# w_ada's later products: from TensorE bursts among the projection cells to running products on VectorE

## What was changed

The bursts and turn_rows go, and with them the copy of rows by ScalarE. Up to three units form a group (22 groups). For each group VectorE multiplies 128 rows of w_ada at a time with the condition's column and adds to a running product in PSUM, for both conditions, 16 steps a group, four operations a load; the last one writes to SBUF. TensorE then adds over the partitions with products one column wide against ones (turn_sums), laid behind cell 13 of a projection tile. The operations lie at set spots of both layers' mLSTM and of the first layer's MLA input and output stages, none in GDN. The numerator and denominator of mLSTM move to column 256 of their banks, and the sum for ckv moves from wb to wa. The DMA scratch size is set to 4096. A load holds two steps of up to 384 columns and is issued behind a stream half, once the load two before it is used up. The diff is cut to its core.

```diff
+MOD_UNITS = 3
+MOD_W = MOD_UNITS * P
+MOD_KS = 2
+MOD_PAIRS = KT // MOD_KS
+MOD_OPS = 2 * MOD_KS
+MOD_SLOTS = 2
...
+def mod_groups():
+    first = [(0, 2 * KT + c) for c in range(KT)] + [(1, c) for c in range(2 * KT)]
+    second = [(1, 2 * KT + c) for c in range(KT)]
+    groups = [first[i:i + 3] for i in range(0, 48, 3)]
+    for size in (3, 3, 3, 3, 2, 2):
+        groups.append(second[:size])
+        second = second[size:]
+    assert not second
+    return groups
+MOD_GROUPS = mod_groups()
+MLSTM_SPOTS = (4, 1, 1, 1, 1, 1, 3)
+IN_SPOTS = (5, 4, 3, 4, 4, 4, 4, 4)
+OUT_SPOTS = (4,) * 12 + (0,) * 4
...
+MOD_AT = [at + (4 * i) // 11 for at, count in MOD_SPOTS.values() for i in range(count)]
...
+        mod_w = sb("mod_weights", [P, MOD_SLOTS, MOD_KS, MOD_W])
+        mod_sum = sb("mod_sums", [P, 2, MOD_W])
...
+        mod_acc = dict(mlstm=[wa[:, TOK:TOK + MOD_W], wb[:, TOK:TOK + MOD_W]])
+        mod_acc["in"] = mod_acc["out"] = [wb[:, 0:MOD_W], wb[:, 512:512 + MOD_W]]
...
             behind = {}
-            for i in range(len(BURSTS)):
-                n, k, _, _ = BURSTS[max(i - FILL_SLOTS, 0)]
-                behind.setdefault(n + k // CELLS + RAW_SLOTS, []).append(i)
+            for i in range(len(MOD_AT)):
+                at = MOD_AT[i - MOD_SLOTS] + 3 if i >= MOD_SLOTS else MOD_AT[0] - 6
+                behind.setdefault(at, []).append(i)
             for n in range(RAW_SLOTS, DEPTH * STREAM_HALVES):
                 stream(n)
                 for i in behind.get(n, ()):
-                    if i < FILL_SLOTS:
-                        sp.wait_ge(fill_ready, 1)
+                    if i < MOD_SLOTS:
+                        sp.wait_ge(mod_ready, 1)
                     else:
-                        sp.wait_ge(fill_free[i % FILL_SLOTS], i // FILL_SLOTS)
-                    sp.dma_start(fill[:, i % FILL_SLOTS, :, :].rearrange("p c n -> p (c n)"),
-                                 io["w_fill"][i, :, :]).then_inc(fill_full[i % FILL_SLOTS], 16)
+                        sp.wait_ge(mod_step, (i - MOD_SLOTS + 1) * MOD_OPS)
+                    w = len(MOD_GROUPS[i // MOD_PAIRS]) * P
+                    sp.dma_start(mod_w[:, i % MOD_SLOTS, :, 0:w], io["w_mod"][i, :, :, 0:w]).then_inc(mod_full[i % MOD_SLOTS], 16)
...
-            def burst(bank, i):
-                _, _, a, quad = BURSTS[i]
-                s = i % FILL_SLOTS
-                pe.wait_ge(fill_full[s], (i // FILL_SLOTS + 1) * 16)
-                for g in range(ROW_GROUPS):
-                    last = mm(bank[g * COND_W:(g + 1) * COND_W, a, HALF:HALF + P], cond[:, quad * ROW_GROUPS + g, :],
-                              fill[:, s, g, :], start=False, stop=(quad == QUADS - 1), skip_group_check=True)
-                last.then_inc(fill_free[s], 1)
-            def turn_rows(bank, tile):
-                pe.wait_ge(fill_taken, fill_taken_by(tile - 2))
-                for a in range(len(turned_in(tile))):
-                    mm(bank[:, a, HALF + P:HALF + P + 2], fill_rows[:, a, :], select,
-                       start=False, stop=True, skip_group_check=True)
+            def sums_left(*spot):
+                at, count = MOD_FIRST[spot], MOD_SPOTS[spot][1]
+                pe.wait_ge(mod_step, (at + count) * MOD_OPS)
+            def turn_sums(bank, tile):
+                if tile not in MOD_TURNS:
+                    return
+                g = MOD_TURNS[tile]
+                pe.wait_ge(mod_step, (g + 1) * MOD_PAIRS * MOD_OPS)
+                if g:
+                    pe.wait_ge(mod_taken, mod_taken_by(tile))
+                for j in range(len(MOD_GROUPS[g])):
+                    for c in range(2):
+                        for q in range(ROW_GROUPS):
+                            at = j * P + q * BLOCK
+                            last = mm(bank[q * BLOCK:(q + 1) * BLOCK, 0, HALF + 2 * j + c:HALF + 2 * j + c + 1],
+                                      mod_sum[:, c, at:at + BLOCK], ones[:, 0:1], start=False, stop=True, skip_group_check=True)
+                last.then_inc(mod_turned, 1)
...
-                        if (tile, k) in BURST_AT:
-                            burst(pj[j % 2], BURST_AT[tile, k])
                         if k == SELECT_AT:
-                            turn_rows(pj[j % 2], tile)
+                            turn_sums(pj[j % 2], tile)
...
                     ahead.cells(16)
                     B.wait("act", "q taken")
+                    sums_left(l, "mlstm", h, 0)
                     B.did(transposed(wa, xt(5)), "k turned")
                     B.did(transposed(wb, xt(6)), "v turned")
...
+            def take_mod(bank, tile):
+                if tile not in MOD_TURNS:
+                    return
+                for j, (layer, at) in enumerate(MOD_GROUPS[MOD_TURNS[tile]]):
+                    to = at + (KT if layer and at >= 2 * KT else 0)
+                    A(mod[:, to, :], bank[:, 0, HALF + 2 * j:HALF + 2 * j + 2], ACT.Identity,
+                      bias=bada[:, layer, at:at + 1]).then_inc(mod_taken, 1)
...
-                tile = n + 2 * j
-                for a, (layer, at) in enumerate(turned_in(tile)):
-                    to = at + (KT if layer and at >= 2 * KT else 0)
-                    A(mod[:, to, :], pj[j % 2][:, a, HALF + P:HALF + P + 2], ACT.Identity,
-                      bias=bada[:, layer, at:at + 1]).then_inc(fill_taken, 1)
-                if tile in FILL:
-                    n = len(FILL[tile])
-                    A(fill_rows[:, 0:n, :], pj[j % 2][:, 0:n, HALF:HALF + P], ACT.Copy).then_inc(fill_taken, 1)
+                take_mod(pj[j % 2], n + 2 * j)
...
+            def mod_steps(*spot):
+                if spot not in MOD_SPOTS:
+                    return
+                for i in range(MOD_FIRST[spot], MOD_FIRST[spot] + MOD_SPOTS[spot][1]):
+                    g, s = i // MOD_PAIRS, i % MOD_SLOTS
+                    w = len(MOD_GROUPS[g]) * P
+                    dve.wait_ge(mod_full[s], (i // MOD_SLOTS + 1) * 16)
+                    for j in range(MOD_KS):
+                        k = (i % MOD_PAIRS) * MOD_KS + j
+                        if k == KT - 1 and g:
+                            dve.wait_ge(mod_turned, g)
+                        for c in range(2):
+                            done = i * MOD_OPS + j * 2 + c
+                            if done >= 2:
+                                dve.wait_ge(mod_step, done - 1)
+                            acc, src = mod_acc[spot[1]][c][:, 0:w], mod_w[:, s, j, 0:w]
+                            to = mod_sum[:, c, 0:w] if k == KT - 1 else acc
+                            if k == 0:
+                                ins = ts(to, src, cond[:, k, c:c + 1], None, ALU.mult)
+                            else:
+                                ins = stt(to, src, cond[:, k, c:c + 1], acc, ALU.mult, ALU.add)
+                            ins.then_inc(mod_step, 1)
...
+                    mod_steps(l, "mlstm", h, 0)
...
+                        if n < TILES - 1:
+                            mod_steps(l, "mlstm", h, 1 + n)
                     B.did(V.memset(cst[:, 2:3], 0.0), "h whole")
+                    mod_steps(l, "mlstm", h, TILES)
+                    mod_steps(l, "mlstm", h, TILES + 1)
...
+                    mod_steps(l, "in", 0, j - 5)
...
+                        mod_steps(l, "out", 0, 2 * f + j)
```

More of the change, by code:

```diff
@@ L40 @@
 STATE_W = P + 2
+NUM_AT = 256
 SM_SCALE = float((128 + 64) ** -0.5)
@@ L55 @@
 BLOCKS_W = 640 // ROW_GROUPS
-QUADS = KT // ROW_GROUPS
-FILL_SLOTS = 2
 HEADS_OF_VALUES = 4
@@ L65 @@
 RAW_SLOTS = 2
[L68 to L87, removed]
@@ new lines, with mod_spots @@
+MOD_GROUPS = mod_groups()
+MLSTM_SPOTS = (4, 1, 1, 1, 1, 1, 3)
+IN_SPOTS = (5, 4, 3, 4, 4, 4, 4, 4)
+OUT_SPOTS = (4,) * 12 + (0,) * 4
+def mod_spots():
+    spots = {}
+    for l in range(DEPTH):
+        heads = l * STREAM_HALVES + STREAM["gates"] + STREAM["gdn"] + 10
+        inner = l * STREAM_HALVES + STREAM["gates"] + STREAM["gdn"] + STREAM["mlstm"]
+        outer = (l + 1) * STREAM_HALVES - STREAM["out"]
+        for h in range(H_C):
+            for i, count in enumerate(MLSTM_SPOTS):
+                at = 0 if i == 0 else (28 + 7 * i) // CELLS
+                spots[l, "mlstm", h, i] = (heads + 10 * h + at, count)
+        if l == 0:
+            for i, count in enumerate(IN_SPOTS):
+                spots[l, "in", 0, i] = (inner + 10 + 2 * i + (2 if i > 1 else 0), count)
+            for i, count in enumerate(OUT_SPOTS):
+                spots[l, "out", 0, i] = (outer + 2 + 2 * i, count)
+    return spots
@@ new lines, with mod_turns @@
+MOD_SPOTS = mod_spots()
+MOD_FIRST = dict(zip(MOD_SPOTS, itertools.accumulate([0] + [c for _, c in MOD_SPOTS.values()])))
+MOD_AT = [at + (4 * i) // 11 for at, count in MOD_SPOTS.values() for i in range(count)]
+assert len(MOD_AT) == MOD_PAIRS * len(MOD_GROUPS)
+def mod_turns():
+    tiles = []
+    for l in range(DEPTH):
+        base = l * STREAM_HALVES
+        heads = base + STREAM["gates"] + STREAM["gdn"] + 10
```

(72 more changed lines are left out.)

## The computation

```python
def _modulate(x, c, p):                  # cut to its products
    shift, scale, gate = split(silu(c) @ p['w_ada'] + p['b_ada'], 3)
    return rmsnorm(x, p['g_pre']) * (1 + scale) + shift, gate

for l in range(DEPTH):                                   # DEPTH = 2
    xp, st = _context_layer(xp, c_ctx, p)                # condition c_ctx
    xs = _latent_layer(xs, c, cache_l, p, ang_row, ang_col)   # condition c
    # in each: y = concatenate([out_a, out_b, out_c]) @ p['w_out']
    #          x = x + gate * _rmsnorm(y, p['g_post'])
```

## Baseline

| | before |
|---|---|
| median of three runs | 3283.55 us (3278.14 to 3288.89) |
| span of the profiled execution | 3284.9 us |
| TensorE matmul busy | 3094.5 us, 94% |
| VectorE busy | 1221.6 us, 37% |
| ScalarE busy | 831.4 us, 25% |
| GpSimd busy | 2047.1 us, 62% |
| mean granted TensorE clock | 0.984 |
| loads of w_ada's burst weights | 256 of 256 KB |

### Profiler output for the unedited kernel

How to read it: one execution, slowest core, us unless ns; L and a number is a source line. 1 busy time by engine, 2 the same in 40 slices (tenths; PEclk the granted TensorE clock), 3 DMA queues, 4 the chain that set the end, 5 groups by cost and what they waited for, 6 DMA issues and landing times. The chain is left out here.

```text
span 3284.9 us, 64747 instructions
## 1 busy us (share of the span) xinstructions
PE 3094.5 (94%) x27490; PEld 2791.5 (85%) x27490; DVE 1221.6 (37%) x2462; ACT 831.4 (25%) x1714; POOL 2047.1 (62%) x2491
## 2 busy tenths in 40 slices
PE   6899999999999999999997999999999999999996
PEld 1488888889999997879986888888999999787996
DVE  1255545532322113442117446655333312345112
ACT  1423433411111213331006324432111122233000
POOL 3273534446666887446877735544777888643886
PEclk9999999999999999999998999999999999999998
DMA  8533433424444221112223322321333222111322
GB/s 327 194 117 91 141 101 105 136 67 126 129 133 134 77 71 65 34 46 102 76 68 116 116 73 82 107 88 58 78 88 87 84 74 73 52 39 38 114 78 113
DMA packets 122034, 319.93 MB, mean 97 GB/s; under 512 B 18256, under 2 KB 27600, under 8 KB 120592
## 3 DMA queue, kind: packets, MB, share of 16 engines
q1 hardware_dynamic: 91008, 263.38, 25.3%
q10 hardware_dynamic: 30736, 52.40, 4.8%
HBM read 302.65 MB, written 13.08 MB: 96 GB/s over the span
## 5 line engine op out<-in xcount | busy, mean ns | idle before, releaser
L501 POOL TENSOR_SCALAR w_hi<-raw 128x256 fp32r<-128x256 f32 x1216 | 1050.8, 889 | 1171.6 <-PE projection L603 676.9
L508 POOL TENSOR_TENSOR w_lo<-raw,w_hi 128x256 fp32r<-128x256 f32 x1232 | 946.3, 799 | 6.3 <-ACT w_hi L1121 6.3
L601 PE MATMUL projection<-h_hi,w_hi 128*128 128x320 f32 x2304 | 763.8, 332 | 7.5 <-ACTq L1349 4.0
L603 PE MATMUL projection<-h_hi,w_lo 128*128 128x320 f32 x2304 | 715.0, 310 | 0.4 <-issue 0.3
L602 PE MATMUL projection<-h_lo,w_hi 128*128 128x320 f32 x2304 | 714.1, 310 | 0.5 <-issue 0.5
L548 PE MATMUL projection<-h_hi,w_hi 128*128 128x320 f32 x1984 | 616.3, 311 | 13.6 <-POOLq L513 11.4
L549 PE MATMUL projection<-h_lo,w_hi 128*128 128x320 f32 x1984 | 613.8, 309 | 0.0
L550 PE MATMUL projection<-h_hi,w_lo 128*128 128x320 f32 x1984 | 613.6, 309 | 0.0
L601 PEld LDWEIGHTS projection<-h_hi,w_hi 128*128 128x128 f32 x2304 | 435.9, 189 | 48.3 <-issue 41.8
L602 PEld LDWEIGHTS projection<-h_lo,w_hi 128*128 128x128 f32 x2304 | 436.6, 189 | 0.7 <-issue 0.7
L603 PEld LDWEIGHTS projection<-h_hi,w_lo 128*128 128x128 f32 x2304 | 434.8, 189 | 0.9 <-issue 0.9
(11 more groups left out here) (400 smaller groups left out, 4317.6 us busy)
## 6 DMA issues: line engine op xcount, KB each, us to landing
raw<-in_w_stream SPq DMA_DIRECT2D x308, 512.0 KB, 3.3
fill<-in_w_fill SPq DMA_DIRECT2D x256, 256.0 KB, 2.7
work<-in_w_ada SPq DMA_DIRECT2D x64, 512.0 KB, 4.9
work<-rows ACTq DMA_DIRECT2D x32, 320.0 KB, 4.0
xo<-rows ACTq DMA_DIRECT2D x32, 320.0 KB, 5.0
xo<-in_x ACTq DMA_DIRECT2D x1, 5120.0 KB, 16.9
work<-in_x ACTq DMA_DIRECT2D x16, 320.0 KB, 5.1
x_kept<-xo ACTq DMA_DIRECT2D x4, 1280.0 KB, 4.5
```

Source lines behind the costliest of these rows:

```text
L501: nc.gpsimd.tensor_scalar(w_hi[:, s, cs, :], raw[:, s, cs, :], 1.0, None, ALU.mult).then_inc(split_part, 1)
L508: nc.gpsimd.tensor_tensor(w_lo[:, s, cs, :], raw[:, s, cs, :], w_hi[:, s, cs, :].bitcast(F32), ALU.subtract).then_inc(split_part, 1)
L601: mm(o, w_hi[:, half, c, :], h_hi[:, k, hs], start=(k == 0), stop=False)
L603: last = mm(o, w_lo[:, half, c, :], h_hi[:, k, hs], start=False, stop=(k == KT - 1))
```

## Measured

Change in run time: -1.4%.

The changed kernel took 3235.61 us (median of four runs, 3229.69 to 3239.13) beside 3280.85 us before (median of four runs, one more than in the table of before): ratio 0.9855, 95% interval 0.984 to 0.987, about 47 us faster by the ratio. The forecast was 3172 us, 112 us faster: the direction came, less than half of the size. At the 2% that parts faster from same, the change counts as same, which had been given 0.02.

The account below looks back on a forecast made before the run. The prediction took TensorE to bound the kernel, its matmuls busy 94% of the span. Sum: 3283.5 - 102 (GDN) - 44 (first mLSTM) + 22 (sums) + 12 (side effects) = 3171.5 us; predicted 3172 us, range 3140 to 3215.

Parts of the forecast that it names:

- I charge 12 us: Whole kernel: 12 us added because GpSimd's split nearly equals TensorE's time a half and stream loads queue behind waits for VectorE.
- fits idle time: VectorE's 704 new operations, 320 us, fit its idle time: 5.4 us before each mLSTM state step, which gets four.
- GDN's nine tenths: In GDN, bursts and turned rows of 46 units cost 113 us; nine tenths, 102 us, were kept as gain.
- a burst's price in mLSTM: First mLSTM: a burst costs TensorE 0.56 us; removing 18 units with their turned rows gains 44 us.
- TensorE's sums: TensorE's 22 groups of one-column products, 1,024 passes, cost an estimated 1 us a group, 22 us.
- Operations of VectorE: VectorE's 704 new operations of up to 384 columns take an estimated 0.45 us each, 320 us.

## Review

### Why the prediction was wrong

The prediction took 146 us of gain (102 in GDN, 44 in the first mLSTM), 22 us for TensorE's new sums and 12 for side effects of loads and GpSimd: 112 us faster. Measured were 47. Experiments weigh the three terms one by one: with all of these products left out the kernel was 117 us faster than before (ratio 0.9643), where 146 had been taken; with sums and VectorE's operations, but on two loads of weights that stay on the chip, 16 of them were gone (0.9694), where 22 had been taken; the loads of the changed kernel took another 53 (0.9855), where 12 had been taken.

- **The main cause, and the step that failed: "I charge 12 us" for loads and GpSimd; it was 53.** The argument that VectorE's work "fits idle time" compared amounts (5.4 us idle before an mLSTM state step, four operations) and not dates, and it looked at the wrong spots: the state steps take 5 of a head's 12 loads, while TensorE's waits in mLSTM stand at the transposes, behind a spot of four loads and 16 operations, and at the sums. A load is issued behind a stream half (8 cells of the main weights), once the load two before it is used up, and SyncE can issue that half only when GpSimd has freed its slot. VectorE so stood 243.7 us waiting for loads, finished its spots late, and TensorE waited 37.4 us for it: at mLSTM's transposes (17.8 us), at the sums (8.1) and at the output steps (11.5). Behind the waits comes the clock: the records put 50 us of the four stages with new work (both mLSTM, the first layer's MLA input and output) at 1.2 GHz, and 17 where the loads stay on the chip. Half of the 33 us is 17; with the 37 that makes 54, and these stages took 51.0 us longer. The waits are measured; the clock's part is reckoned from its records. The Trainium skill, TensorE: Matmul & The Clock Gate, section on HAM oscillation, tells of a kernel in which each wait for data between tiles drops the clock, so that the next tile starts at the lower one. The traces here agree in kind, though not for every stop: full clock before a stop of 2.0 us, 0.92 on average in the 20 us behind it, and no half clock behind stops of 1.5, 1.8 and 1.9 us in the same stage.
- **It isn't the loads alone.** With all loads as they are but 14 of 16 of VectorE's steps cut to 16 columns the kernel was 46 us faster than the changed one (0.9713), although VectorE then waited for loads 351 us. What counts is when the last load's work ends: its arrival and the arithmetic behind it against the work that TensorE still has in front of it. With each load one stream half earlier in the queue and everything else the same, 28 us came back (0.9768): TensorE's waits for this work were gone, and in one stage (MLA input and MLA of the first layer) the main stream was held up, for 15 us more than in the changed kernel.
- **A second step that failed: GDN's nine tenths were too many.** Predicted 102 us of 113; measured 57.5 + 20.6 = 78 us with the products left out. The step argued from VectorE's waits for TensorE, 0.9 us each in the mean, that TensorE was always the late one. It looked at one engine and at a mean: with the bursts gone TensorE's stops in GDN, added up from the list of waits, rise from 26 to 35 us in layer 0 and from 23 to 35 in layer 1, which is 21 of the 35 us missing, and the largest rise is in a stop on ScalarE, which squares q there: 11.8 us in each layer, where it had been nothing in the first and 1.8 in the second. The other 14 us stay open. The rows for layer 0 stand under this list. With the bursts put back as TensorE work alone into the kernel that leaves the products out, the cover shows again: a unit (four bursts, 2.2 us) cost 0.7 us in GDN at one a tile and 1.4 at two, but 2.1 in mLSTM. Before, the bursts had cost more (20.6 us against 10.8 at one a tile, 57.5 against 41.2 at two). Of these 26 us the turned rows, 0.23 us each, are 11; the clock could be about 8 (27 us of the two stages at 1.2 GHz before, 10 with bursts put back); the rest, loads and copies perhaps, stays open.
- **Held:** a burst's price in mLSTM (44 us predicted, 40.9 measured). TensorE's sums were put too high but near: 1 us a group, 22 us in all, predicted; from the last start before a group (794.24 us) to the second start behind it (795.24) it is 1.00 us where 0.29 would do, so 0.71 a group and 15.6 in all, and 16 were measured together with VectorE's operations. GpSimd hardly slowed down: 900 and 803 ns an operation in place of 889 and 799, with VectorE busy 49% of the span in place of 37%.
- **Operations of VectorE** were put at 0.45 us and start every 0.53 us, 371 us of busy time in place of 320. The Trainium skill, VectorE: DVE Perf Modes, section on why PSUM operands drop a tier, keeps 32-bit work with an operand in PSUM at the plain 1x rate. The traces are in line with it: an operation takes 617 ns at 384 columns and, in the run whose steps take 16 columns, 233 ns, which is 1.04 ns a column. The difference did not matter: with the loads kept on the chip, all operations and sums together cost 16 us.

Who waited for whom, TensorE in layer 0's GDN, first before the change, then after it. The line numbers moved: L639, L1292 and L627 of the kernel before are L686, L1346 and L674 of the changed one. The stops on ScalarE's L1286 and on VectorE did not exist there before:

```profile
PE wb L627 <- issue: 16.6, 12, 2.6
PE wa L639 <- ACT work L1292: 8.1, 4, 2.1
```

```profile
PE wa L686 <- ACT work L1286: 11.8, 4, 3.7
PE wb L674 <- issue: 9.4, 9, 1.5
PE wa L686 <- ACT work L1346: 6.0, 4, 1.5
PE wa L674 <- DVE work L1789: 2.5, 4, 0.6
```

### What to carry to other kernels

Work moved into another engine's idle time is free only if it ends in time: follow one spot through its dates, from the load's place in the queue over its arrival and the operations behind it to the first instruction of the bounding engine that needs the bank, instead of comparing sums of idle and busy time. Where one engine issues side loads and the main stream in one fixed order, their place is a cost in both directions: late, they starve the side work (53 us here); early, they hold up the stream (15 us in one stage). And filler between the steps of a dependent chain can cost less than its length (here 0.7 to 1.4 us for 2.2), so taking it out gives less: find how much by stages with different amounts of it.

### What the runs showed of the hardware

- Short stops of TensorE can cost more than their length: 37.4 us of waits, 0.8 to 3.6 us long, went with 51.0 us in the four stages where they stood, since stretches at 1.2 GHz follow some of them. In both mLSTM stages the clock records show 10 and 7 us at half clock in the changed kernel and none before, without products, with the loads kept on the chip and with the loads a half earlier. Not every stop does it: in the changed kernel's first mLSTM half clock follows the stops of 2.0, 2.9 and 2.0 us and none of those of 1.9, 1.5 and 1.8. And in GDN, where the stops rose by 21 us, the records show hardly another share of half clock: 27 us before, 20 in the changed kernel, 30 with the products left out.
- 704 operations of VectorE with running products in PSUM ran beside GpSimd's split, from SBUF to SBUF, with GpSimd's two operations within 1.3% of before (900 and 803 ns); with the loads kept on the chip they were 906 and 812 ns, without any of the products 905 and 811. So the small rise does not come from VectorE.
- A product one column wide with 32 columns of weights is busy 12 ns a pass in the mean (12.4 us for 1,024), against 15 ns for one of 32 columns: the one with 32 times fewer columns is only a fifth cheaper. These are shares of TensorE's busy time and not the price in a dense stream: a group of 48 such passes adds 0.71 us there, 15 ns a pass.
